# Gathers of the second expert table: number n issued only once number n minus 3 has landed

## What was changed

GpSimd, before it issues v gather n (numbered through the ring), waits until tile n - 3 has landed as a whole. For the first three v gathers, that tile is one of the last three u gathers. The earlier waits stay, and so do the gathers, their order, the ring, and all the consumers.

```diff
 SLOTS = 16
+AHEAD = 3
...
                     for k in range(TOPK):
                         n = v_tile(g, k)
                         free_slot(pool, n)
+                        wait_landed(pool, n - AHEAD)
                         pool.indirect_dma_start(
                             ring[:, slot(n), :], None, expert_v,
                             bass.IndirectOffsetOnAxis(ap=v_idx[:, g, k:k + 1], axis=0),
```

## What the kernel has to compute

```python
x = x + mix                                   # a mixer layer, 72 weight tiles of 1 MB
xn2 = rmsnorm(x, norm_ffn_g)
q = (xn2 @ w_query).reshape(t, 8, 256)        # 16 weight tiles
...                                           # scores against 2 x 128 keys, top 16 of each, top 16 of the sums
idx = i1[a] * 128 + i2[bsel]                  # (t, 8 heads, 16): one of 16384 experts
u = jnp.take(expert_u, ib, axis=0)            # rows of 2048 float32 = 8 KB
act = jax.nn.gelu(jnp.einsum('td,thkd->thk', xb, u), approximate=False)
vv = jnp.take(expert_v, ib, axis=0)           # rows of 8 KB
y = jnp.einsum('thk,thkd->td', gb * act, vv)
out = rmsnorm(x + y, norm_final_g)
```

## Where the time went without the edit

| | before |
|---|---|
| median of 3 executions | 474.87 us (474.37 to 475.11) |
| the profiled execution: its time, span of its slowest core | 475.66 us, 473.8 us |
| spans of the 8 cores | 468.1 to 473.8 us |
| read from HBM by the slowest core | 161.80 MB, 342 GB/s over the span |
| busy: TensorE, VectorE, ScalarE, GpSimd | 54%, 27%, 7%, 14% |
| u gathers issued | 277.1 to 351.7 us |
| dot products | 315.5 to 390.9 us |
| v gathers issued | 357.0 to 430.7 us |

### One profiled run, no edit

How to read it: one execution, slowest core, us unless ns; L and a number is a source line. 1 busy time by engine, 2 the same in 40 slices (tenths; PEclk the granted TensorE clock), 3 DMA queues, 4 the chain that set the end, 5 groups by cost and what they waited for, 6 DMA issues and landing times.

```text
span 473.8 us, 4334 instructions; the slowest of 8 cores (468.1 to 473.8 us)
## 1 busy us (share of the span) xinstructions
PE 255.0 (54%) x1606; PEld 97.3 (21%) x1606; DVE 125.7 (27%) x245; ACT 32.8 (7%) x58; POOL 66.4 (14%) x73
## 2 busy tenths in 40 slices
PE   0599899977965665557655543400000007665644
PEld 0486354213821222100022211100000000000000
DVE  0322121000400000000020350479989980000001
ACT  2411210000010000200000010000010001000000
POOL 3000000000000000000000047003434444332000
PEclk9998888888865555755559675555555555667796
DMA  7999999999999999999999999999999999999970
GB/s 231 337 339 344 344 331 342 344 329 342 349 337 333 330 349 343 332 344 347 342 322 344 336 345 342 340 344 332 313 344 326 349 344 342 333 333 318 350 265 37
DMA packets 22492, 154.54 MB, mean 326 GB/s; under 512 B 3453, under 2 KB 3453, under 8 KB 3713
## 3 DMA queue, kind: packets, MB, share of 16 engines
q1 hardware_dynamic: 13104, 94.64, 59.0%
q0 software_dynamic: 9216, 59.31, 37.1%
q10 hardware_dynamic: 152, 0.32, 0.3%
HBM read 161.80 MB, written 0.26 MB: 342 GB/s over the span
## 4 chain that ended last, share of the span: by engine, by line
SPq 41%; DMA 34%; PE 10%; issue 10%; DVE 3%; ACT 1%; DVEq 0%; ACTq 0%; POOLq 0%
SPq L224 41%; DMA ring<-expert_v,v_idx 16%; DMA ring<-weights 9%; DMA ring<-expert_u,idx 7%; PE ps L311 3%; PE ps L278 2%; DMA x_nat<-x_window 2%; PE ps L446 2%; PE ps L301 1%; DVE xnT L758 0%; PE ps L318 0%; ACT x_nat L468 0%; PE ps L291 0%; PE ps L435 0%; DVE x_nat L693 0%
## 5 line engine op out<-in xcount | busy, mean ns | idle before, releaser
L446 PE MATMUL ps<-ring,x_nat 128*32 128x512 f32 x256 | 50.4, 876 | 114.9 <-DMA ring<-expert_v,v_idx 114.9
L278 PE MATMUL ps<-ring,xnT 128*32 128x256 f32 (+1 forms) x512 | 75.2, 601 | 25.8 <-DMA ring<-weights 25.8
L250 POOL DMA_INDIRECT ring<-expert_u,idx x32 | 30.1, 941 | 309.8 <-DVE idx L722 264.3
L758 DVE SCALAR_TENSOR_TENSOR xnT<-ring,ps 128x2048 f32<-128x2048 f32 x32 | 71.1, 2283 | 1.9 <-DMA ring<-expert_u,idx 1.2
L278 PEld LDWEIGHTS ps<-ring,xnT 128*32 128x32 f32 (+1 forms) x512 | 25.6, 149 | 75.2 <-issue 71.6
L446 PEld LDWEIGHTS ps<-ring,x_nat 128*32 128x32 f32 x256 | 7.0, 128 | 158.1 <-issue 158.1
L404 PE MATMUL ps<-ring,mixT 128*32 128x512 f32 x128 | 28.8, 988 | 19.2 <-DMA ring<-weights 18.4
L259 POOL DMA_INDIRECT ring<-expert_v,v_idx x32 | 31.5, 985 | 47.5 <-DVE xnT L758 24.3
L278 PE MATMUL ps<-ring,work 128*32 128x256 f32 x256 | 23.3, 506 | 23.7 <-DMA ring<-weights 23.7
L784 DVE TENSOR_TENSOR work<-ps,g_final 128x512 f32<-128x512 f32 x1 | 0.7, 692 | 76.3 <-ACT work L541 76.3
L278 PEld LDWEIGHTS ps<-ring,work 128*32 128x32 f32 x256 | 9.4, 135 | 37.8 <-issue 36.4
(11 more groups left out here) (161 smaller groups left out, 154.0 us busy)
## 6 DMA issues: line engine op xcount, KB each, us to landing
ring<-weights SPq DMA_DIRECT2D x88, 1024.0 KB, 33.6
x_nat<-x_window SPq DMA_DIRECT2D x2, 1024.0 KB, 9.1
ring<-expert_u,idx POOLq DMA_INDIRECT x32, 30.0
ring<-expert_v,v_idx POOLq DMA_INDIRECT x32, 36.7
smalls<-small ACTq DMA_DIRECT2D x1, 297.5 KB, 7.8
out<-work SPq DMA_DIRECT2D x1, 256.0 KB, 2.0
sxT<-gains ACTq DMA_DIRECT2D x1, 18.0 KB
```

What stands on the lines that cost most here:

```text
L250: pool.indirect_dma_start(ring[:, slot(n), :], None, expert_u, bass.IndirectOffsetOnAxis(ap=idx[:, g, k:k + 1], axis=0))\
L278: last = nc.tensor.matmul(ps[g * rows_of:(g + 1) * rows_of, bank, 0:width], lhs(k, g), w[:, kk * 1024 + g * width:kk * 1024 + (g + 1) * wi ...
L446: last = nc.tensor.matmul(ps[b * OWN:(b + 1) * OWN, 4, :], spread[:, g, k, :], v[:, b * BLOCK:(b + 1) * BLOCK], start=False, stop=g == 1 a ...
L758: nc.vector.scalar_tensor_tensor(out=products[k % 2], in0=u, scalar=1.0, in1=x_rep, op0=ALU.mult, op1=ALU.mult, accum_out=dots[:, g, k:k + ...
```

## On the chip

Slower: a run takes 1.8% more time than it did.

| | before | after |
|---|---|---|
| median | 474.81 us (474.37 to 475.11) | 483.43 us (482.34 to 484.70) |
| ratio after / before | | 1.0182, 95% interval 1.0164 to 1.0201 |
| spans of the 8 cores, profiled execution | 468.1 to 473.8 us | 479.1 to 483.2 us |

The kernel became 8.6 us slower. The page after (slowest core, here core 3) in the lines that answer to the earlier trace rows: 40 slices of the span, then packets, MB and share of queue 0.

A forecast was written before the change was run, and what follows sets the result against it. The prediction took the kernel to be bound by its DMA transfers, at about 340 GB/s. Engines going dry, +5 to +6 us, and a shorter TensorE tail, -1 to -3 us, summed to about +4 us: 479 us, range 473 to 488 us.

The forecast's parts named there:

- two unfinished gathers, 4.8 us of transfers, on average just cover GpSimd's issue and the start of the transfer, 3 to 4 us: At each v gather's release: two gathers left, 4.8 us, just cover an estimated 3 to 4 us on average.
- the rate nearly holds, and unequal engines cost 6% to 8% of 80 us, +5 to +6 us: From first v issue to last landing: engines running ahead go dry, costing 6% to 8% of 80 us, +5 to +6 us.
- rows are dropped at random, so the engines have unequal work: In the v gathers: random drops load the 16 engines unequally and the slowest sets the landing; reason for +5 to +6 us.
- the first v issue moves from 357 to about 380 us: At the start of the v gathers: GpSimd's first v issue comes later, at about 380 us instead of 357.
- landings spaced out shorten TensorE's last stretch, -1 to -3 us: At TensorE's end: one or two tiles remain behind the last landing instead of a 5.53 us stretch, -1 to -3 us.
- the slowest engine always has its next rows queued, so no time is lost, 472.5 us: In the v transfers: no time lost where it matters, only the shorter tail stays, 472.5 us; faster by over 0.2% given 0.24.

## Review

### Why the prediction was right in direction and wrong in size

The forecast was +4 us with slower as the likeliest, inside 473 to 488 us; the kernel took 483.4 us, +8.6 us. The direction held, and so did the idea that a short queue lets DMA engines run dry. The loss of rate was put at about half of what it measured, and the reason given for it, rows dropped at random, is wrong.

**The main cause.** With only three v gathers in flight, a v tile arrives every 2.72 us in place of 2.40 us (means of 8 cores, waits of TensorE). Over 31 tiles that is 9.9 us; the stretch from the first v tile to the last wait grew from 73.8 to 84.4 us, somewhat more, as one core before had its last three tiles after one wait. With the waits among v gathers alone, and none on the u gathers, the kernel took 485.4 us against 475.1 us, a cost no smaller than that of the whole change (483.4 against 474.8 us); four in flight in place of three gave it all back (475.9 against 475.6 us).

| gathers in flight | us per v tile, mean of 8 cores | GB/s from 400 to 450 us, mean of 8 cores | issue to landing, us, slowest core | kernel, us |
|---|---|---|---|---|
| up to 16 (before) | 2.40 | 337 | 36.7 | 474.8 |
| 4 | 2.41 | 327 | 9.8 | 475.9 |
| 3 (the change) | 2.72 | 293 | 7.2 | 483.4 |
| 1 | 6.19 | 126 | 5.4 | 601.0 |

**The step: two unfinished gathers, 4.8 us of transfers, on average just cover GpSimd's issue and the start of the transfer, 3 to 4 us.** Of these 3 to 4 us the profile before showed only the 0.98 us of the issue; the rest was a guess. The size was about right: with one gather in flight a tile takes 6.19 us from landing to landing, 3.8 us beyond its own 2.4 us of transfers. Of these 3.8 us, 0.8 lie between a landing and the next issue, 1.7 between the issue and the first row, and 0.3 between the last row and the landing; the rest is that the rows took 3.3 us and not 2.4, since the first rows are slow (784 ns against 327) and the engines do not start together. The Trainium skill, DMA: Bandwidth & Descriptors, section "Anatomy of one DMA — SWDGE (gpsimd) path", gives a fixed cost of about 2.0 us plus the bytes at 436 GB/s; an estimate by that page of the Trainium skill is 3.8 us for 0.80 MB. The trace has 5.4 us from issue to landing, with 0.98 us of GpSimd's instruction in it: 2.0 us outside the rows (1.7 and 0.3), as the Trainium skill has it, but 3.3 us of rows where its rate gives 1.8. The measurement decides.

**The step: the rate nearly holds, and unequal engines cost 6% to 8% of 80 us, +5 to +6 us.** This is the term that was mis-sized. It measured +10.6 us over a stretch of 73.8 us, 14%. The sum was this term less 1 to 3 us at TensorE's end, about +4 us; measured were +10.6 us, +0.1 us at the end, and -1.9 us for a first tile that came earlier. The margin is thin: 2.6 gathers would be needed and three were there, 0.4 of a gather or 1.0 us, while the 16 completions of one gather still lay 2.2 to 2.6 us apart. The packet records show what was lost between 400 and 450 us, on the mean of 8 cores with 1,700 to 2,100 rows each: the rate fell from 337 to 293 GB/s, of which the busy share of the engines, 0.997 to 0.911, is two thirds, and longer rows, 384 to 404 ns on the mean, one third. The forecast counted idle engines alone. The slow rows are of the kind that a lone gather begins with: rows over 600 ns went from 8.8% to 11.2% of all, while the median stayed at 309 ns. That an engine which has run dry pays for it again in its next row fits this; that these rows are the first ones after an idle engine was not shown for three in flight.

**The step: rows are dropped at random, so the engines have unequal work.** This was the reason given for the loss, and it is wrong. With 32 of 128 rows dropped evenly over the engines the waits cost 9.0 us (472.9 to 481.9 us), where with random drops they cost 8.6. A tile came every 2.35 us without the waits and every 2.65 us with them (means of 8 cores). The even drops did leave fewer engines idle (busy share 0.949 in place of 0.911 with random drops), but the rows grew longer still (414 ns in place of 404), and the rate ended at 298 GB/s against 337 without the waits. Engines end a gather apart even with equal rows: the completions of a u gather, whose rows are all fetched, lay 4 to 7 us apart by the median of each core in the kernel before.

**The step: the first v issue moves from 357 to about 380 us.** It moved to 383.9 us, and the first tile came no later for it (390.6 to 388.7 us, mean): the v rows had been queued behind the u rows anyway. What that leaves is a hole, 214 GB/s in place of 321 between 380 and 390 us. With the waits on the u gathers alone the kernel took 478.1 against 475.1 us, about a third of the whole cost; beside the lower rate the hole added little or nothing, as the kernel without it took 485.4 us.

**The step: landings spaced out shorten TensorE's last stretch, -1 to -3 us.** They did not. The row it was read from, three tiles in one stretch of 5.53 us, was that of one core; on the other seven of the profile before only one tile was left after the last wait. The mean of this stretch went from 1.7 to 1.8 us. After the change the last tile took 1.93 us on most cores; before it was mostly 1.06 us. On core 3 the granted clock over the last tile is 0.50 after, the 1.2 GHz level, and 1.00 before, the 2.4 GHz level; TensorE had stood idle for 0.79 us just before that tile after the change. A gain at the end does exist, in another place: the engines end closer together. Between 450 and 460 us, when all gathers were issued in the kernel before, it moved 285 GB/s; with four in flight it was 324, and this paid for a rate 4% lower until then. The +10.6 us at three in flight are measured to the last landing, so they are net of such a gain.

**The rival: the slowest engine always has its next rows queued, so no time is lost, 472.5 us.** It fell at three gathers in flight. With four the kernel took 475.9 us, no more than the 475.6 us of the kernel before, but not for this reason: the rate was lower there too, and the end made up for it.

What stays open: how the loss at three divides between the way itself (from a landing to the next gather's own landing), the spread of the engines, and the slow rows that follow idle time. The lone gather shows that the way alone would fit, 6.2 us against 7.2 us of transfers for three tiles; the even drops show that a spread of 1.1 to 1.6 us, no wider than that of a lone gather (1.3 to 1.7 us), still costs 9 us; and four in flight show that another 2.4 us of queue is enough. No run took the remaining spread away.

### What to carry to other kernels

Before limiting how many transfers are in flight, measure the time from landing to landing of a lone one and divide it by the time per transfer at the full rate: here 6.19 / 2.40 = 2.6. Then leave at least one more than that number rounded up, since a landing waits for the latest of 16 engines: here three cost 1.8% and four cost nothing. Test it, as this is one kernel and one transfer size. And do not read an effect at the end of the kernel from the slowest core of one profile: look at all of them. Nor take the time alone for the rate: with four in flight the rate was 3% to 4% lower for most of the stretch, and engines that end together hid it.

### What the runs showed of the hardware

Gathers into partitions 0 to 95 ran at 240 GB/s (slowest core; 232 to 254 over the cores between 400 and 450 us), although as many bytes over all 128 partitions, with a quarter of the rows left out evenly, ran at 334 to 339 GB/s. The rows themselves were slower, a median of 520 to 565 ns against 309 ns, with the engines never idle; the kernel with them took 505.5 us where that with the even drops took 472.9. The Trainium skill, DMA: Bandwidth & Descriptors, section "The descriptor swizzle", says that in a 1 MiB transfer over 128 partitions each of the 16 engines writes one port of SBUF, four neighbouring partitions and the four 32 above them. That the even drops drew the completions together agrees with this. With partitions 96 to 127 left out, eight of those sixteen sets are written only by half, and 240 is 0.71 of 338; that the ports are what limits there is an inference, which no run tested.

The rows that start a gather after idle time were slow. With one gather in flight at a time, the first 16 rows of 8 KB to start took 784 ns on the mean and the others 327 ns (median 309 ns). The mean row took 384 ns with up to 16 gathers in flight, 393 ns with four, 404 ns with three.
